# An eight-core attention block: each core owns one early and one late chunk, and branch B runs by head pairs

## The chip, the cores and the metric

The kernel runs on all 8 cores of one Trainium2 chip. Each core computes 128 of the 1024 tokens of the output. The metric is the device time in microseconds of the slowest core. There is no traffic between cores: each reads the whole input and the weights from memory and projects the keys and values of all tokens itself.

## The reference, cut to what matters

```python
CHUNK, SEQ = 64, 1024            # 16 chunks
h = rms_norm(x, pre_norm_g); proj = h @ w_in     # qa,ka,va,ga,cq,ckv,kr,gb,gm
# A: 8 heads of 64, 2 kv heads; chunk c reads chunks c-1 and c, ALiBi bias, a sink per head
ya = (swa_sink_attention(qa, ka, va, sinks) * silu(ga)) @ a_w_o
# B: 8 heads, 64 columns without and 32 with rotary; a query sees all keys up to the end of its own chunk
q  = rms_norm(cq) @ w_uq         # per head: q_nope (64), q_rope (32)
kv = rms_norm(ckv) @ w_ukv       # per head: k_nope (64), v (64); k_rope (32) shared by the heads
s  = (q_nope k_nope + rope(q_rope) rope(kr)) * 96**-0.5
s  = where(key < (query // CHUNK + 1) * CHUNK, s, -1e30)
yb = ((softmax(s) @ v) * silu(gb)) @ b_w_o
merged = sigmoid(gm0) * ya + sigmoid(gm1) * yb
x + rms_norm(merged @ w_out, post_norm_g)
```

All is in float32. The kernel makes each product of three: every operand is split into a high part that TensorE takes in one pass (type fp32r) and the rest, and high x high, high x low and low x high are added up (`product`, lines L1111 to L1113). A split is one copy on ScalarE (`split_hi`, L518; evictions from PSUM likewise) and one subtraction on VectorE (L795) or GpSimd (`split_lo`, L425).

## The kernel before

A core owns two neighbouring chunks, 2c and 2c+1, as one tile of 128 queries. The keys are ordered with the own chunks first, then chunk 2c-1, then all others.

The program of each engine is written out by hand and runs in order; semaphores tie them. In order of time:

- Latents of all tokens (L1147 to L1153, eight slices k of the model width), sums of squares by a product with ones (L1176), then the projections of the own tokens (`project`).
- Transposes of the latents, gate projection gb, branch A's scores (`sa`), the queries of B (`q`), the values of all tokens (`v`).
- Branch A's probabilities are transposed (`paT`: two units per kv head, since a core's queries see three chunks, 192 keys), the keys of B are projected per head pair p and half hf (`keys`, units `kn`), branch A's values are multiplied in (`oa`, L1317), the queries are turned (`qT`). Keys go to kT_h and kT_l, one head after the other, 96 rows each: 64 of the head and the rotary 32, which are the same for all heads and are spread by two DMAs of GpSimd.
- Branch B's loop over 8 heads h. `scores(h)` makes 128 queries x 1024 keys in two halves of 3 products with 512 columns each (L1338 to L1340; two more rows carry the mask, the other keys' scores are all computed). VectorE takes the maximum (L987), ScalarE the exponential with its row sum (L710), TensorE turns the probabilities, four transposes per half (`turn_probs`, L1116), ScalarE and VectorE evict and split them into pT (`probs_hi` L729, `probs_lo` L982), and `values(h)` (L1368) makes eight products of 256 columns, high and low side by side. Between these, TensorE works off the 16 slices of the merge gates (`merge_gates`, slices of w_gm, 6 products of 512 columns each), which need nothing of the attention. The order on TensorE is: first turn of h, half of scores(h+2), gates(2h+2), second turn, other half, gates(2h+3), values(h).
- Weights come through a ring: SyncE loads a slice of w_gm into one of 5 places when the slice five before has been used (L380), ScalarE splits it, VectorE or GpSimd makes the low part. The output weights w_ao, w_bo (OWN_SLOT) are loaded from h = 3 on into places of keys no longer used, each behind `b_s`.
- `ua_out` on VectorE (L1048, L1052) finishes branch A while head 0 runs; ScalarE's ua_h (L745) waits for its semaphore ua_mul and stands behind both evictions of head 0.
- The output part: a row sum's reciprocal goes into the gate, the gated value is split, `out_a`, `out_b`, merge, `output`, norm, store.

PSUM has 8 banks; a unit takes the next one in turn (`begin`), and `freed(unit)` is the semaphore of its eviction.

## Time and profile before

| | |
|---|---|
| three runs, median | 182.18 us (181.01 to 183.27) |
| the profiled execution | 179.88 us, its span 178.1 on the slowest core, 177.6 on the fastest |
| TensorE busy | 170.8 us, 96% of the span |
| VectorE, ScalarE, GpSimd busy | 144.3, 140.2, 75.4 us |
| granted clock, mean of core 3 | 0.990 |
| chain that ended last | TensorE 62%, VectorE 19%, DMA 7% |

Read the busy shares with care: a product's duration overlaps the next one's, so the distance from start to start is what a product costs. Only an engine that others wait for sets the time; the idle time of the others shows how much room they have.

### The profile page before, as it was taken

To read this page: it belongs to the slowest core of one execution; us is meant where nothing else is said; L and a number is where in the kernel's file an instruction comes from. 1 tells how busy PE (TensorE), PEld (TensorE's weight loads), DVE (VectorE), ACT (ScalarE), POOL (GpSimd) and SP (SyncE) were. 2 spreads that over 40 slices of the span, in tenths; PEclk is the share of its full clock that TensorE was granted. 3 is DMA by queue.
4 is the path that set the end of the run, shared out by engine and by line. 5 is a ranking of instruction groups with operands and counts; after the bars stand their busy time and mean duration, and the time that the engine had idled before them with its cause. 6 is when DMAs were issued, how large, how long until landed. Compare 5 with 4: busy or idle time off the path is not lost.

```text
span 178.1 us, 2779 instructions; the slowest of 8 cores (177.6 to 178.1 us)
## 1 busy us (share of the span) xinstructions
PE 170.8 (96%) x987; PEld 149.3 (84%) x987; DVE 144.3 (81%) x219; ACT 140.2 (79%) x238; POOL 75.4 (42%) x58
## 2 busy tenths in 40 slices
PE   7999999999999999999999999999999999999970
PEld 7999999999789889888868788888888788777960
DVE  0567999999997999999967688577677887998952
ACT  4598999669998995698899886859888989942751
POOL 0460000039005338850077087075397578773002
PEclk9999999999999999999999999999999999999995
DMA  5999999998976470999400356998999999950003
GB/s 148 244 274 252 289 310 302 340 337 270 284 247 182 103 226 5 213 251 257 168 2 0 120 158 199 225 265 277 273 269 288 290 340 345 309 191 0 4 2 118
DMA packets 12095, 37.27 MB, mean 209 GB/s; under 512 B 1792, under 2 KB 2208, under 8 KB 12080
## 3 DMA queue, kind: packets, MB, share of 16 engines
q1 hardware_dynamic: 10944, 34.87, 64.9%
q0 software_dynamic: 992, 2.21, 6.2%
q8 instruction: 8, 0.13, 0.3%
q14 instruction: 7, 0.06, 0.1%
q10 hardware_dynamic: 144, 0.00, 0.0%
HBM read 34.72 MB, written 0.52 MB: 198 GB/s over the span
## 4 chain that ended last, share of the span: by engine, by line
PE 62%; DVE 19%; DMA 7%; SPq 3%; issue 3%; ACT 2%; POOL 1%; POOLq 1%; DVEq 0%; ACTq 0%
PE ps L1111 15%; PE ps L1113 14%; PE ps L1112 14%; PE ps L1116 8%; DMA xwraw<-in_xw 7%; DVE w_l L795 6%; PE ps L1368 4%; DVE xacc L819 3%; PE ps L1340 2%; PE ps L1339 2%; PE ps L1338 2%; DVE c L844 2%; DVE xr_l L831 2%; PE ps L1317 1%; SPq L362 1%
## 5 line engine op out<-in xcount | busy, mean ns | idle before, releaser
L425 POOL TENSOR_TENSOR w_l<-raw,w_h 128x1024 fp32r<-128x1024 f32 x15 | 41.4, 2764 | 50.5 <-ACT w_h L518 49.3
L518 ACT ACTIVATE w_h<-raw 128x1024 fp32r<-128x1024 f32 (+1 forms) x39 | 38.4, 1018 | 2.5 <-PE ps L1113 1.1
L1111 PE MATMUL ps<-w_h,xo_h 128*128 128x512 f32 (+2 forms) x80 | 29.9, 374 | 0.3 <-DVE w_l L795 0.2
L795 DVE TENSOR_TENSOR w_l<-raw,w_h 128x1024 fp32r<-128x1024 f32 (+1 forms) x24 | 30.2, 1276 | 0.0
L1113 PE MATMUL ps<-w_h,xo_l 128*128 128x512 f32 (+2 forms) x80 | 29.2, 365 | 0.0
L1112 PE MATMUL ps<-w_l,xo_h 128*128 128x512 f32 (+2 forms) x72 | 26.1, 362 | 0.0
L982 DVE TENSOR_TENSOR pT<-ps,pT 128x512 fp32r<-128x512 f32 x16 | 11.0, 691 | 9.5 <-ACT pT L729 9.5
L1111 PEld LDWEIGHTS ps<-w_h,xo_h 128*128 128x128 f32 x80 | 15.1, 188 | 4.3 <-DVE w_lx L795 0.6
L1113 PEld LDWEIGHTS ps<-w_h,xo_l 128*128 128x128 f32 x80 | 15.1, 188 | 2.3
L425 POOL TENSOR_TENSOR own_l<-own_raw,own_h 128x1024 fp32r<-128x1024 f32 x6 | 14.3, 2401 | 2.9 <-DVE own_l L795 2.9
L1112 PEld LDWEIGHTS ps<-w_l,xo_h 128*128 128x128 f32 x72 | 13.6, 189 | 1.8
L729 ACT ACTIVATE pT<-ps 128x512 fp32r<-128x512 f32 x16 | 9.4, 596 | 6.6 <-PE ps L1116 6.6
L433 POOL TENSOR_TENSOR c<-c,stats 128x256 f32<-128x256 f32 x1 | 0.6, 612 | 26.5 <-DVE stats L847 26.5
L831 DVE SCALAR_TENSOR_TENSOR xr_l<-xwraw,stats,xr_h 128x768 fp32r<-128x768 f32 (+1 forms) x9 | 8.4, 929 | 3.0 <-ACT xr_h L541 2.4
L987 DVE TENSOR_REDUCE stats<-ps 128x1 f32<-128x1024 f32 x8 | 9.7, 1217 | 0.1
L1116 PE MATMUL ps<-ident,p_b 128*128 128x128 f32 x64 | 9.4, 272 | 0.0
L710 ACT ACTIVATE p_b<-ps,stats 128x1024 f32<-128x1024 f32 x8 | 8.9, 1116 | 0.5 <-DVE stats L987 0.5
L1368 PEld LDWEIGHTS ps<-pT,v_hl 128*128 128x128 f32 x64 | 8.7, 189 | 0.7
L1368 PE MATMUL ps<-pT,v_hl 128*128 128x256 f32 x64 | 9.0, 283 | 0.0
L819 DVE TENSOR_TENSOR xacc<-xacc,xsq 128x1024 f32<-128x1024 f32 x7 | 8.6, 1222 | 0.1
L1116 PEld LDWEIGHTS ps<-ident,p_b 128*128 128x128 f32 x64 | 7.6, 140 | 1.1
L541 ACT ACTIVATE xr_h<-xwraw,stats 128x768 fp32r<-128x768 f32 (+1 forms) x8 | 7.1, 890 | 1.6 <-DMA xwraw<-in_xw 1.5
(257 smaller groups left out, 472.8 us busy)
## 6 DMA issues: line engine op xcount, KB each, us to landing
raw<-in_w_gm SPq DMA_DIRECT2D x16, 512.0 KB, 6.1
xwraw<-in_xw SPq DMA_DIRECT2D x7, 384.0 KB, 9.6
raw<-in_w_out SPq DMA_DIRECT2D x5, 512.0 KB, 7.9
xwraw<-in_xw SPq DMA_DIRECT2D x8, 272.0 KB, 8.3
raw<-in_w_gb SPq DMA_DIRECT2D x4, 512.0 KB, 7.7
own_raw<-in_w_ao SPq DMA_DIRECT2D x4, 512.0 KB, 8.0
own_raw<-in_w_bo SPq DMA_DIRECT2D x4, 512.0 KB, 7.1
raw<-in_w_cq SPq DMA_DIRECT2D x4, 384.0 KB, 11.2
```

The source lines that it names most:

```text
L425: pool.tensor_tensor(lo, src, hi.bitcast(f32), ALU.subtract).then_inc(lo_pool, 1)
L518: act.activation(hi, src, ACT.Copy).then_inc(hi_ready(n)[0], 1)
L795: dve.tensor_tensor(lo, src, hi.bitcast(f32), ALU.subtract).then_inc(lo_ready(n)[0], 1)
L819: dve.tensor_tensor(xacc[:, :], xacc[:, :], xsq[:, k % 2, :], ALU.add).then_inc(x_acc, 1)
L831: dve.scalar_tensor_tensor(xr_l[:, s, a:b], x_rest[:, a:b], g, xr_h[:, s, a:b].bitcast(f32), ALU.mult, ALU.subtract)\
L982: dve.tensor_tensor(pT[:, h % 2, ts, 1, :], ps[:, turn_bank(h, half), :].rearrange("p (t q) -> p t q", q=P), pT[:, h % 2, ts, 0, :].bitcas ...
L987: dve.tensor_reduce(nmax_b[:, h:h + 1], ps[:, 2 * (h % 2):2 * (h % 2) + 2, :].rearrange("p b c -> p (b c)"), AX.X, ALU.max, negate=True).t ...
L1111: mm(out, l_h, r_h, start=first, stop=False)
L1112: mm(out, l_h, r_l, start=False, stop=False)
L1113: return mm(out, l_l, r_h, start=False, stop=last)
L1116: return nc.tensor.transpose(out, src, ident[0:src.shape[0], 0:src.shape[0]])
L1368: ins = mm(ps[:, 6 + p % 2, e * 2 * P:(e + 1) * 2 * P], values_of(t)[:, p, 2 * e:2 * e + 2, :].rearrange("p s d -> p (s d)"), pT[:, e, t, ...
```

## The change

Core c owns chunk c and chunk c+8. For chunk c all visible keys lie in the first half of the key order, so its queries (called X) are multiplied with 512 keys; chunk c+8 (Y) with all 1024. A block of 128 rows is now two heads of a pair p with 64 queries each. The queries without rotary are laid out block-diagonally over the pair (qd_h, qd_l, zeros elsewhere), so that one product with 128 rows of keys kn of both heads gives both heads' scores. The rotary parts, high and low, are stacked (q: high, high, low; k: high, low, high; 96 rows, and two of mask) so that one product replaces three. A half row of scores is 4 products of 512 columns; a pair has three of them (X, and Y's two halves). The pair's probabilities are three sets of four transposes, numbered n = 3p to 3p+2. values(p, e) has four products of 256 columns (X and Y) and four of 128 (Y only).

The keys are evicted whole (128 rows), the spreading DMAs are gone. Branch A's chunk sees 128 keys: one transposed unit per kv head instead of two, and value products of 256 columns. GpSimd clears qd_h and qd_l and makes the stacked rotary tiles q3 and k3. The order of all engines in the loop is written anew, as are the places and the load conditions of the output weights (the first two are now loaded behind w_gm 5 and w_gm 6 without a wait).

```diff
-UNITS += [("paT", g, j) for g in range(AKV) for j in range(2)]
+UNITS += [("paT", g) for g in range(AKV)]
...
-            own_after = [SLOT["w_gm", i] for i in (8, 10, 12, 14, 15, 15)] + [SLOT["w_out", i] for i in (0, 1)]
+            own_after = [SLOT["w_gm", i] for i in (5, 6, 7, 8, 12, 15, 15, 15)]
...
-                    act.activation(kT_h[0:BN, 2 * p, cs], ps[0:BN, b, :], ACT.Copy)
-                    act.activation(kT_h[0:BN, 2 * p + 1, cs], ps[BN:2 * BN, b, :], ACT.Copy).then_inc(unit_hi, 1)
+                    act.activation(kn_h[:, p, cs], ps[:, b, :], ACT.Copy).then_inc(unit_hi, 1)
...
             splits("w_gm", 3, 4)
-            b_exps(0)
+            exp_x(0)
+            exp_y(0)
             splits("w_gm", 4, 5)
-            for h in range(BH - 1):
-                if h % 2 == 1:
-                    gm_copy(h // 2)
-                probs_hi(h, 0)
-                b_exps(h + 1)
-                if h == 0:
-                    splits("w_gm", 5, 6)
-                probs_hi(h, 1)
-                if h == 0:
+            for p in range(NPAIR - 1):
+                probs_hi(3 * p)
+                if p == 0:
                     act.wait_ge(ua_mul, 1)
                     act.activation(ua_h[:, :, :], u_a[:, :, :], ACT.Copy).then_inc(ua_hi, 1)
-                else:
-                    for n in ahead(h, AHEAD):
-                        split_hi(n)
-                if h in EARLY_HI:
-                    split_hi(OWN_SLOT[EARLY_HI[h]])
+                splits("w_gm", 4 * p + 5, 4 * p + 6)
+                exp_x(p + 1)
+                splits("w_gm", 4 * p + 6, 4 * p + 7)
+                probs_hi(3 * p + 1)
+                probs_hi(3 * p + 2)
+                gm_copy(p)
+                if p:
+                    split_hi(OWN_SLOT[2 * p - 2])
+                splits("w_gm", 4 * p + 7, 4 * p + 8)
+                exp_y(p + 1)
+                if p < 2:
+                    splits("w_gm", 4 * p + 8, 4 * p + 9)
+                if p:
+                    split_hi(OWN_SLOT[2 * p - 1])
...
+            for p in range(NPAIR - 1):
+                probs_lo(3 * p)
+                if p == 0:
                     ua_out()
+                max_x(p + 1)
+                if p:
+                    values_sum(p - 1)
+                if p == 0:
                     dve.wait_ge(ua_hi, 1)
                     dve.tensor_tensor(ua_l[:, :, :], u_a[:, :, :], ua_h[:, :, :].bitcast(f32), ALU.subtract).then_inc(ua_lo, 1)
+                if p == 2:
+                    gate_rows()
+                probs_lo(3 * p + 1)
+                probs_lo(3 * p + 2)
+                splits("w_gm", 4 * p + 5, 4 * p + 7)
+                max_y(p + 1)
+                splits("w_gm", 4 * p + 7, 4 * p + (9 if p < 2 else 8))
...
+            def scores(p, c, half):
+                out, ks = ps[:, 1 + half if c else 0, :], slice(half * W, (half + 1) * W)
+                mm(out, qr_s[0:3 * BR + 2, p, c, :, :].rearrange("k e q -> k (e q)"), kr_s[0:3 * BR + 2, ks], start=True, stop=False)
+                return product(out, qd_h[:, p, c, :], qd_l[:, p, c, :], kn_h[:, p, ks], kn_l[:, p, ks], False, True)
...
+                pe.wait_ge(b_pTl, 3 * p + 3)
+                qs = slice(HALF * e, HALF * (e + 1))
                 for t in range(TT):
+                    l = values_of(t)[:, p, 2 * e:2 * e + 2, :].rearrange("p s d -> p (s d)")
+                    if t < HT:
+                        ins = mm(ps[:, PV_BANK[p], e * 2 * P:(e + 1) * 2 * P], l, pT[:, 0:2, t, :, qs],
+                                 start=(t == 0), stop=(t == HT - 1), skip_group_check=True)
+                    else:
+                        ins = mm(ps[:, PV_BANK[p], e * 2 * P + P:(e + 1) * 2 * P], l, pT[:, 2, t - HT, :, qs],
+                                 start=False, stop=(t == TT - 1), skip_group_check=True)
...
+            for p in range(NPAIR - 1):
+                turn_probs(3 * p)
+                scores_x(p + 1)
+                merge_gates(4 * p + 2)
+                turn_probs(3 * p + 1)
+                turn_probs(3 * p + 2)
+                merge_gates(4 * p + 3)
+                scores_y(p + 1)
...
+                values(p, 0)
+                merge_gates(4 * p + 4)
...
+                values(p, 1)
+                merge_gates(4 * p + 5)
```

## Rows read from the trace of the kernel before

**Rows 1.** The page, part 1: busy us (share of the span) and instructions
```profile
PE 170.8 (96%) x987; PEld 149.3 (84%) x987; DVE 144.3 (81%) x219; ACT 140.2 (79%) x238; POOL 75.4 (42%) x58
```

**Rows 2.** Who waited for whom, TensorE: us in total, times, longest
```profile
PE ps L1111 <- POOL w_l L425: 0.3, 1, 0.3
PE ps L1111 <- DVE w_l L795: 0.2, 1, 0.2
```

**Rows 3.** Busy by stretch: us, then each engine's busy us (instructions), clock, DMA, GB/s
```profile
122.50:128.50 6.00, 6.00 (x36) 5.18 (x35) 3.64 (x5) 4.76 (x8) 3.27 (x2) 1.00 0.90 257
```

**Rows 4.** The chain that ended last: start us, us, what
```profile
82.11 1.75 PE ps L1116 x16
...
89.78 2.46 PE ps L1317 x8
...
104.92 0.24 PE ps L1338
...
109.55 0.94 PE ps L1368 x8
110.48 0.44 PE ps L1116 x4
...
135.60 0.43 PE ps L1111
...
141.30 0.50 PE ps L1111
```

**Rows 5.** Timeline of TensorE: start us, us, engine, line, operation, tiles, count
```profile
2.75 2.55 PE L1132 MATMUL ps<-warm 128*128 128x128 f32 x11
5.00 0.85 PE L1147 MATMUL ps<-wb_h,xo_h 128*128 128x288 f32 x2
5.64 0.85 PE L1150 MATMUL ps<-wb_l,xo_h 128*128 128x288 f32 x2
...
27.72 0.95 PE L1150 MATMUL ps<-wb_l,xr_h 128*128 128x288 f32 x6
28.51 0.95 PE L1153 MATMUL ps<-wb_h,xr_l 128*128 128x288 f32 x6
...
32.50 1.84 PE L1176 MATMUL ps<-ones,xacc 128*128 128x1 f32 x16
34.20 0.36 PE L1111 MATMUL ps<-w_h,xo_h 128*128 128x256 f32 x1
```

**Rows 6.** Groups of instructions, VectorE: count, busy us, mean ns, idle before
```profile
L987 DVE TENSOR_REDUCE stats<-ps 128x1 f32<-128x1024 f32 x8 | 9.7, 1217 | 0.1
L961 DVE TENSOR_TENSOR kT_l<-ps,kT_h 64x512 fp32r<-64x512 f32 x8 | 5.5, 693 | 0.1
```

**Rows 7.** Timeline of ScalarE in head 0, columns as in rows 5
```profile
104.10 1.06 ACT L518 ACTIVATE w_h<-raw 128x1024 fp32r<-128x1024 f32 x1 [0.21 <-DMA raw<-in_w_gm]
105.06 0.58 ACT L729 ACTIVATE pT<-ps 128x512 fp32r<-128x512 f32 x1
105.54 1.11 ACT L710 ACTIVATE p_b<-ps,stats 128x1024 f32<-128x1024 f32 x1
106.54 0.20 ACT L710 ACTIVATION_READ_ACCUMULATOR p_b<-ps,stats 128x1 f32 x1
```

**Rows 8.** Timeline of VectorE in head 0
```profile
106.28 1.40 DVE L1048 TENSOR_TENSOR u_a<-ps,u_a 64x512 f32<-64x512 f32 x2
107.72 0.69 DVE L1052 TENSOR_TENSOR u_a<-u_a,gT_a 128x512 f32<-128x512 f32 x1
```

**Rows 9.** Loads into raw: the one at 104.5, then all from 80 to 150
```profile
DMA to landing us min/median/max: 4.3/4.3/4.3
...
DMA to landing us min/median/max: 4.1/6.1/8.5
```

**Rows 10.** Busy by stretch behind the last product, columns as in rows 3
```profile
173.00:174.00 1.00, 0.00 (x0) 0.00 (x0) 0.78 (x3) 0.68 (x4) 0.00 (x0) 1.00 0.00 0
174.00:175.00 1.00, 0.00 (x0) 0.00 (x0) 0.73 (x1) 0.27 (x1) 0.59 (x1) 0.76 0.00 0
```

More of the change, by code:

```diff
@@ L1174, in _ @@
                     pe.wait_ge(x_acc, KD - 1)
[L1175 to L1176 removed]
+                    for u in range(TT + 1):
+                        first = u * P if u < TT else HALF
+                        ins = mm(ps[:, bank(("b", t)), CB + u:CB + u + 1], xacc[:, first:first + P], ones[:, 0:1], start=True, stop=True)
                 end(ins)
```

526 lines of the change are left out of this document (265 added, 261 removed).

## The prediction

> **What bounds the kernel now.** I read the page's busy shares first, then TensorE's waits, then the stage table, then the chain of waits, and last the timelines of ScalarE and VectorE around the first attention rounds. TensorE is busy 170.8 of 178.1 us [rows 1]. After its start-up it waits twice, 0.3 and 0.2 us [rows 2]. In the attention loop a head takes 6.00 us, all busy [rows 3]. The reader should see a kernel paced by one in-order stream of products: time is won by shortening this stream, and lost wherever the other engines miss the moment at which it asks. ScalarE is 79% busy and VectorE 81% [rows 1], so the second thing happens easily.
>
> The prices are distances between starts in the chain of waits, since busy durations overlap [rows 4]: four transposes 0.44 us (0.109 each), a product of 512 columns 0.23, of 256 columns 0.94 / 8 = 0.118. One head is 8 transposes, 6 score products, 12 gate products and 8 value products: 0.87 + 1.40 + 2.80 + 0.94 = 6.01 us, which is the 6.00 of the stage table, so these prices can be trusted for the new loop.
>
> **The change on TensorE, before the loop.** The probabilities of branch A need 8 transposes instead of 16: half of 1.75 us, -0.87 [rows 4]. Queries need 4 + 8 transposes instead of 8: 4 x 0.109 = +0.44. Branch A's value products go from eight of 512 columns in 2.46 us to eight of 256. At 0.12 they are 0.96 us; the old ones took 0.31 each where 0.23 is usual, some pause per wait, and I keep 0.2 for it: 1.2 us, -1.3 (bounds 0.96 and 8 x 0.22, so -1.5 to -0.7). The ninth sum of squares adds two records of 0.106 us, 1.70 / 16 [rows 5]: +0.2. Together -1.5 us. The scores' 48 products stay 48: 16 half rows times 3 become 12 times 4. Projections, keys, values, gates and the output part keep their products.
>
> **In the loop.** Transposes go from 64 to 48: 16 x 0.109 = -1.74. Values go from 64 products of 256 columns to 32 of 256 and 32 of 128. No row has such a product with 128 columns. From below it is half of a 256-column one, 0.059 (-1.9 us in all); from above it costs as one with 512, 0.23 (+3.6). The nearest rows are the sums of squares, one column wide with a full load of weights, at 0.106 [rows 5], and the transposes, 128 wide, at 0.109: loading weights seems to hold the pace there, and I take 0.107: 32 x 0.011 = -0.35. The Trainium skill, "TensorE: Matmul & The Clock Gate", Back-to-back issue gap, gives about 81 ns sustained for 128 columns with their weight loads; by it this term would be about -1.2 us and the whole sum 0.8 lower. The nearest rows here disagree with it by a quarter, and I keep the rows. The late weights of before (0.43 and 0.50 us where a product takes 0.23, [rows 4]) sit at the old loop's end, whose order is replaced: -0.4. The loop gives -2.5, and TensorE in all -4.0 us.
>
> **The other engines** lose work too: on VectorE 8 evictions of keys (0.69 each), 4 of probabilities, and half of four maxima (1.22 each) [rows 6]; on ScalarE 8 of keys and 4 of probabilities, 0.58 each [rows 7]. Added are 8 small operations on branch A's scores and four reciprocals, about 2 us on VectorE, under branch A's value projections, where TensorE has work. GpSimd loses the two copies that spread the rotary key and gains two clears and two small splits; its results are asked for only several us later. All this frees engines off the path and counts nothing. What counts is order. For the numbers below: a split of weights takes ScalarE 1.0 us per start, an eviction 0.5 (0.6 until it ends), an exponential of 512 about 0.7 with its sum read, half of one of 1024 plus its 0.2 [rows 7].
>
> **A new wait in round p = 0.** After the first transposes ScalarE now does: evict them, *wait for ua_mul*, ua_h, split w_gm 5, exp_x(1), split w_gm 6, evict the second and third set. Before, ua_h stood behind both evictions. ua_mul comes from VectorE after it has done the low part: two sums 1.40 and one product 0.69 [rows 8]. Shift before by -1.5: the first turn ends at 104.92 - 1.5 = 103.4 [rows 4]. w_gm 4 lands at 104.1 - 1.5 = 102.6 and is split until 103.55; eviction 103.55, low part 104.15, sums 104.75, ua_mul 106.85, ua_h 106.9, w_gm 5 at 107.4, exp_x(1) 108.4, w_gm 6 at 109.1, evictions 110.1 and 110.6, last low part 111.2 to 111.9. TensorE has from 103.4 only scores_x 0.93, gates 1.4, two turns 0.87, gates 1.4 and scores_y 1.87 before values(0,0) asks: 109.9. A stall of 2.0 us; everything behind it on TensorE, gates and the next turn, waits with it. If w_gm 6 lands late, since two slices of the output weights now load beside it, up to 1 us more.
>
> **A wait for a transfer in p = 1 and 2.** w_gm 4p+6 may load only when gates(4p+1), the last work of the round before, is done, and its split now stands *ahead* of two evictions that the same round's values need. Chain: issue 0.1, landing L, split 1.0, evictions 0.5 + 0.6, low part 0.7 = L + 2.9. TensorE has 0.44 + 0.93 + 1.4 + 0.87 + 1.4 + 1.87 = 6.9 us of work between. Stall = L - 4.0 per round. Before, L was 4.3 for a slice with one other in flight, and 6.1 in the median of 18 [rows 9]. In these rounds one other slice is issued 2.3 us earlier and none right behind, as in the 4.3 row; I take 4.5, 0.5 us each, 1.0 together. By the Trainium skill, "DMA: Bandwidth & Descriptors", Anatomy of one DMA, 512 KB would land in an estimated 2.0 + 1.2 = 3.2 us and this wait would be nil; the shortest landing in the rows is 4.1, and they decide.
>
> **Sum.** -4.0 + 2.0 + 1.0 = -1.0 us. The profiled execution took 179.88 us (span 178.1 and 1.8 around it); it becomes 178.9. The median of the three runs is 182.18, so I forecast 181.2. The end behind values(3,1) keeps its order: its sum, gate and low part still hide under out_a(1) and out_b(0).
>
> **Rivals.**
> 1. *No new wait counts* (20%): the loads land by 4.0 us and TensorE's other bubbles or looser starts absorb the first wait: -4.0, 178.2 us. For it: VectorE and ScalarE lose some nine us each. Against: the waits above follow from program order, not from load.
> 2. *The weight loads decide, slower* (12%): L at the median 6.1 gives 2.1 + 2.1, and w_gm 6 one more us: -4.0 + 3.0 + 4.2 = +3.2, 185.4 us. With the first stall at 2.0 the gain is gone from L = 5.0 on. For it: the slices with an output-weight slice beside them. Against: [rows 9], the 4.3 us.
> 3. *Narrow products cost as wide ones* (6%): 32 x (0.23 - 0.107) = +3.9 on the forecast, 185.1 us.
> 4. *The clock falls in the first stall* (7%): TensorE does nothing from 173.0 on, and the granted clock still reads 1.00 up to 174.0 and 0.76 in the next microsecond [rows 10]; a stall of 2 us comes close to that. The price: the first products of 288 columns start 0.32 us apart at 5.00, later ones 0.79 / 6 = 0.13 [rows 5], and TensorE needed from 2.75 to about 8 us to come from the one pace to the other, some 5 us of work at half pace or less: about +2.5, 183.7 us. The Trainium skill's page on TensorE says, in its Part 1, that an idle array falls back to half clock; the rows here agree for the end of the kernel.
> The forecast has 55%, with a range of its own of 179.6 to 183.0 (L from 4.1 to 5.2, the bounds of branch A's products, and the runs' spread of 1 us).
>
> **How the numbers follow.** 2% is 3.6 us, about what a measurement of this kernel tells from no change. Faster by that is below 178.5: most of rival 1 and a sliver of the forecast, 0.18. Slower is above 185.8: part of rivals 2 and 3, 0.07. Within: 0.75. The range takes in the forecast, most of rival 1, rival 4 and the near half of rival 2: 177.8 to 184.4.
>
> **What would show it.** Right: a round of the loop in about 11.5 us plus its stall (before 12.0); one gap on TensorE ahead of the first values product, ended by VectorE's low part of pT, near 2 us; ScalarE idle before ua_h until VectorE; gaps near 0.5 us in the next two rounds with ScalarE waiting for w_gm loads. 48 p_b transposes at 0.109 and 128-column products at 0.107 start to start. Scores begin 1.5 us earlier. Wrong: no gap, or a gap of over 3 us, or a granted clock under 1 in the loop, or the narrow products at over 0.15 us.

## The result, and the profile after

The changed kernel takes 189.85 us in the median of five runs (187.10 to 198.69); the kernel before, run beside it, 182.08. The ratio is 1.0365, 95% interval 1.0311 to 1.042: slower by 3.7%, where the forecast said 181.2 us and gave "slower" 7%. That ratio, like those below, is taken from the runs free of the chip's slower state, here without the longest (198.69 us, with a mean granted clock of 0.81 to 0.91 on the cores of one die) and the one of 190.45 us, so it is not the ratio of the two medians. Repeated later beside other kernels it was 1.0415 (1.0371 to 1.0459). The profiled execution is the one of 190.45 us (span 188.7 us); both dies show the same median span, 185.6.

The page of the changed kernel, part 1 and the clock of part 2, to be held against [rows 1]:

```profile
PE 173.4 (92%) x969; PEld 152.5 (81%) x969; DVE 135.1 (72%) x217; ACT 130.3 (69%) x226; POOL 72.6 (39%) x57
...
PEclk9999999979999999799999999669999999999998
```

VectorE lost 9.2 us of work and ScalarE 9.9, as the diff says. TensorE executes 18 instructions fewer and is *longer* busy. Two things are new: it is idle 15 us and not 7, and its clock has notches. Who waited for whom, TensorE of core 1 from 46 us on, against [rows 2]:

```profile
PE ps L1425 <- DVE pT L1006: 4.8, 2, 4.1
PE ps L1155 <- DVE w_l L825: 1.8, 1, 1.8
PE ps L1155 <- POOL own_l L444: 1.0, 1, 1.0
PE ps L1160 <- DVE pT L1006: 0.6, 1, 0.6
```

Two waits of 0.5 us together have become 8.2 us. The second and the third (the low part of a slice of w_uq, and of an output weight) were in no term of the forecast's sum, and the largest was priced too low. The stretches with their granted clock (columns as in [rows 3]), first behind the sums of squares and behind the wait at 73 us, then around the wait at 119 us:

```profile
36.00:38.00 2.00, 2.00 (x15) 2.00 (x15) 1.97 (x7) 0.30 (x1) 0.00 (x0) 0.78 0.92 295
38.00:40.00 2.00, 2.00 (x11) 2.00 (x11) 1.51 (x3) 0.00 (x0) 1.80 (x3) 0.50 0.25 100
40.00:42.00 2.00, 2.00 (x17) 2.00 (x16) 0.57 (x1) 1.46 (x4) 1.92 (x5) 0.87 0.00 0
72.00:74.00 2.00, 0.65 (x4) 0.65 (x5) 1.97 (x3) 0.00 (x0) 1.76 (x3) 1.00 0.00 0
74.00:76.00 2.00, 2.00 (x7) 1.55 (x6) 1.93 (x6) 0.39 (x1) 1.83 (x5) 0.67 0.03 8
76.00:78.00 2.00, 2.00 (x6) 1.56 (x5) 1.88 (x7) 0.60 (x1) 1.78 (x5) 0.50 0.00 0
```

```profile
114.00:118.00 4.00, 1.45 (x7) 0.83 (x5) 0.00 (x0) 2.26 (x5) 2.37 (x1) 1.00 1.01 240
118.00:120.00 2.00, 0.41 (x2) 0.44 (x3) 1.84 (x3) 1.19 (x3) 0.00 (x0) 0.76 0.92 303
120.00:122.00 2.00, 2.00 (x10) 1.90 (x10) 1.71 (x2) 1.31 (x2) 0.64 (x1) 0.50 0.98 369
122.00:124.00 2.00, 2.00 (x7) 1.52 (x5) 0.00 (x0) 0.95 (x2) 1.73 (x1) 0.50 0.60 246
124.00:126.00 2.00, 2.00 (x10) 1.97 (x9) 0.61 (x1) 1.06 (x1) 0.00 (x0) 0.53 0.28 55
```

TensorE's clock falls to 0.50, its lower level of 1.2 GHz, after each of these and comes back some microseconds later. At 0.50 products of 512 columns start 0.43 us apart (122.29, 122.72, 123.14 on core 1), at 1.00 0.23 us: this is the busy time that grew.

For the sum over the kernel I take the first starts on TensorE from the timelines of all eight cores and their means, in us. "Falls" counts the cores on which the clock goes to 0.50 behind the sums of squares, behind the w_uq wait (w_uq are the weights of the two products that make the queries q), and around the first values product. The last four columns are experiments told below.

| stretch of TensorE | before | after | uv | order | fill | final |
|---|---|---|---|---|---|---|
| first product of keys and values A at | 33.9 | 34.9 | 34.6 | 34.4 | 34.6 | 35.0 |
| from there to branch A's scores | 30.6 | 32.3 | 32.5 | 32.4 | 32.2 | 31.3 |
| to branch B's first scores | 33.7 | 34.4 | 31.6 | 33.9 | 34.2 | 31.7 |
| to the last product | 73.7 | 78.2 | 78.3 | 75.3 | 76.9 | 72.8 |
| of that, first scores to first values | 10.8 | 15.6 | 15.9 | 13.1 | 15.8 | 12.4 |
| of that, out_a(0) to the merged rows | 11.0 | 12.9 | 12.9 | 12.9 | 12.9 | 11.6 |
| falls of the clock | 0, 0, 0 | 6, 5, 8 | 5, 0, 8 | 2, 4, 0 | 4, 5, 0 | 2, 0, 0 |

The sum is 171.9 before and 179.8 after, 7.9 us. The loss has four places that the experiments take up: ahead of branch A's scores 1.7; from there to branch B's scores 0.7, where the forecast had about 1.7 of gain; the first round; and the tail, 1.9. A fifth, 1.0 us ahead of the first product of keys and values A, stays in every variant; 0.2 of it are the two products more, the rest was not looked into. With no wait in it, the stretch from the first scores to the first values takes 12.4 us in the new order ("final", the same on all eight cores), so of its 15.6 us 3.2 are loss. One fall more stands further down in "order" (125.7 us, one core) and in "uv" (143.8 us, one core).

**The place nobody had looked at.** Timelines of VectorE and GpSimd around 70 us on core 1:

```profile
68.16 0.94 DVE L825 TENSOR_TENSOR w_l<-raw,w_h 128x768 fp32r<-128x768 f32 x1
69.03 1.40 DVE L934 SCALAR_TENSOR_TENSOR ckvT_l<-ps,stats,ckvT_h 128x512 fp32r<-128x512 f32 x2
70.35 2.95 DVE L825 TENSOR_TENSOR w_l<-raw,w_h 128x768 fp32r<-128x768 f32 x1
```

```profile
70.11 2.37 POOL L444 TENSOR_TENSOR w_l<-raw,w_h 128x1024 fp32r<-128x1024 f32 x1 [3.54 <-ACT w_h L530]
```

The same subtraction takes 0.94 us at 68.16 and 2.95 at 70.35. It begins 0.24 us after GpSimd's and ends 0.82 after that one ends. The kernel before had the same pair (core 1; all eight cores have it in this order, VectorE ahead by 0.05 to 0.07 us):

```profile
66.88 0.94 DVE L795 TENSOR_TENSOR w_l<-raw,w_h 128x768 fp32r<-128x768 f32 x1
```

```profile
66.93 3.15 POOL L425 TENSOR_TENSOR w_l<-raw,w_h 128x1024 fp32r<-128x1024 f32 x1 [3.73 <-ACT w_h L518]
```

There VectorE came first by 0.05 us; GpSimd took 3.15 instead of 2.37, and TensorE noticed nothing. In the changed kernel GpSimd is first on all eight cores, by 0.2 us on six and by 0.7 to 0.8 on two. The near tie, decided the other way, costs TensorE a wait of 1.8 us on the six, with a fall of the clock behind it on five, and of 0.9 on the two. The Trainium skill, "SBUF — State Buffer", section "SBUF: two separate sides", states that a VectorE operation with two inputs in SBUF and a GpSimd operation share a pair of ports as an exclusive lock, so that whichever starts first holds it for its whole instruction. By that rule the second one should end its own duration after the first one has ended, and to within 0.12 us it does: before, VectorE ends at 67.82, and 2.37 later is 70.19 where GpSimd ended at 70.08; after, GpSimd ends at 72.48, and 0.94 later is 73.42 where VectorE ended at 73.30.

Two more such meetings stand ahead of branch A's scores, with GpSimd's low parts of w_gb 0 and w_gb 3 (weights of the gate projection gb). VectorE's operations there, first core 3 of the changed kernel, then core 3 of the kernel before:

```profile
53.78 4.30 DVE L893 TENSOR_SCALAR c<-c,stats 128x256 f32<-128x256 f32 x8
60.09 4.55 DVE L825 TENSOR_TENSOR w_l<-raw,w_h 128x1024 fp32r<-128x1024 f32 x2
```

```profile
53.12 2.19 DVE L863 TENSOR_SCALAR c<-c,stats 128x256 f32<-128x256 f32 x8
58.69 2.36 DVE L795 TENSOR_TENSOR w_l<-raw,w_h 128x1024 fp32r<-128x1024 f32 x2
```

GpSimd's splits begin at 55.29 and 60.86 in the changed kernel, at 55.05 and 60.63 in the kernel before. There the first meets only the end of the normalisations c, and the second comes when VectorE's last split of the pair is already running. In the changed kernel both come in the middle of VectorE's work, VectorE is late, and TensorE waits 1.41 us for w_gb. This is so on the two cores whose clock did not fall behind the sums of squares; on the other six TensorE comes 1.5 us later, and there is no such wait. So the 1.7 us of this stretch are a fall on six cores and a collision on two.

**The first round.** ScalarE and TensorE of core 1:

```profile
109.21 0.59 ACT L755 ACTIVATE pT<-ps 128x512 fp32r<-128x512 f32 x1
112.60 0.63 ACT L765 ACTIVATE ua_h<-u_a 128x512 fp32r<-128x512 f32 x1 [2.80 <-DVE u_a L1093]
113.14 1.04 ACT L530 ACTIVATE w_h<-raw 128x1024 fp32r<-128x1024 f32 x1
...
116.58 1.06 ACT L530 ACTIVATE w_h<-raw 128x1024 fp32r<-128x1024 f32 x1 [1.74 <-DMA raw<-in_w_gm]
117.55 1.07 ACT L755 ACTIVATE pT<-ps 128x512 fp32r<-128x512 f32 x2
```

```profile
119.59 1.19 PE L1425 MATMUL ps<-pT,v_hl 128*128 128x256 f32 x4 [4.14 <-DVE pT L1006]
120.58 0.95 PE L1428 MATMUL ps<-pT,v_hl 128*128 128x128 f32 x4
...
134.06 0.74 PE L1425 MATMUL ps<-pT,v_hl 128*128 128x256 f32 x4
134.64 0.56 PE L1428 MATMUL ps<-pT,v_hl 128*128 128x128 f32 x4
135.03 0.45 PE L1155 MATMUL ps<-w_h,xo_h 128*128 128x512 f32 x1
```

The chain is the forecast's, link by link, plus 1.74 us for the transfer of w_gm 6. The wait is 2.3 to 4.1 us over the cores. ScalarE's wait for ua_mul is 2.80 us on all eight; where w_gm 6 is on time (three cores) TensorE waits 2.3 to 2.5 us, on the five others 2.4 us and what ScalarE waits for w_gm 6. The order makes 2.3 us or a little more, the late slice up to 1.7. In the second round, at full clock, four narrow products take 135.03 - 134.64 = 0.39 us, 0.098 each.

### The profile page after: what moved, and what is told of

Read it like the earlier page. It is cut to its first block, busy times and chain, and to the rows that moved or that the text cites. A ratio compares the mean times of both kernels' runs of the same rounds, so it can differ in the third digit from the quotient of the medians.

```text
span 188.7 us, 2717 instructions; the slowest of 8 cores (182.6 to 188.7 us)
## 1 busy us (share of the span) xinstructions
PE 173.4 (92%) x969; PEld 152.5 (81%) x969; DVE 135.1 (72%) x217; ACT 130.3 (69%) x226; POOL 72.6 (39%) x57
## 4 chain that ended last, share of the span: by engine, by line
PE 63%; DVE 14%; DMA 8%; ACT 5%; issue 4%; POOL 3%; POOLq 0%; ACTq 0%
PE ps L1155 15%; PE ps L1156 14%; PE ps L1157 14%; DMA raw<-in_w_gm 6%; DVE w_l L825 5%; PE ps L1191 4%; PE ps L1194 4%; PE ps L1197 4%; POOL own_l L444 3%; DVE pT L1006 3%; PE ps L1160 3%; DMA stats<-in_g_pre 2%; ACT w_h L530 2%; PE ps L1425 2%; DVE ckvT_l L934 1%
## 5 line engine op out<-in xcount | busy, mean ns | idle before, releaser
L444 POOL TENSOR_TENSOR w_l<-raw,w_h 128x1024 fp32r<-128x1024 f32 x15 | 36.7, 2452 | 61.7 <-ACT w_h L530 61.7
L825 DVE TENSOR_TENSOR w_l<-raw,w_h 128x1024 fp32r<-128x1024 f32 (+1 forms) x24 | 33.4, 1407 | 9.2 <-ACT w_h L530 9.2
L1006 DVE TENSOR_TENSOR pT<-ps,pT 128x512 fp32r<-128x512 f32 x12 | 7.9, 686 | 11.0 <-ACT pT L755 11.0
L1425 PE MATMUL ps<-pT,v_hl 128*128 128x256 f32 x32 | 6.4, 329 | 4.8 <-DVE pT L1006 4.8
L1425 PEld LDWEIGHTS ps<-pT,v_hl 128*128 128x128 f32 x32 | 5.4, 223 | 6.3 <-issue 5.6
L755 ACT ACTIVATE pT<-ps 128x512 fp32r<-128x512 f32 x12 | 6.7, 593 | 3.8 <-PE ps L1160 3.8
L985 DVE TENSOR_TENSOR kn_l<-ps,kn_h 128x512 fp32r<-128x512 f32 x8 | 5.4, 689 | 4.4 <-ACT kn_h L688 4.4
L855 DVE SCALAR_TENSOR_TENSOR xo_l<-xwraw,stats,xo_h 128x256 fp32r<-128x256 f32 x8 | 3.8, 479 | 6.4 <-ACT xo_h L546 6.3
L530 ACT ACTIVATE own_h<-own_raw 128x1024 fp32r<-128x1024 f32 x8 | 8.3, 1067 | 0.0
L559 ACT ACTIVATE xsq<-xwraw 128x1024 f32<-128x1024 f32 x7 | 7.3, 1050 | 0.4 <-DVE xacc L849 0.4
```

The lines of the kernel that those rows point to most:

```text
L444: pool.tensor_tensor(lo, src, hi.bitcast(f32), ALU.subtract).then_inc(lo_pool, 1)
L530: act.activation(hi, src, ACT.Copy).then_inc(hi_ready(n)[0], 1)
L825: dve.tensor_tensor(lo, src, hi.bitcast(f32), ALU.subtract).then_inc(lo_ready(n)[0], 1)
L1006: dve.tensor_tensor(pT[:, n % 3, :, 1, :], ps[:, turn_bank(n), :].rearrange("p (t q) -> p t q", q=P), pT[:, n % 3, :, 0, :].bitcast(f32), ...
L1425: ins = mm(ps[:, PV_BANK[p], e * 2 * P:(e + 1) * 2 * P], l, pT[:, 0:2, t, :, qs], start=(t == 0), stop=(t == HT - 1), skip_group_check=True)
```

## The experiments

Times are ratios to the kernel before, run beside each; the durations are from one profiled execution each.

**Fill the first stall.** Ahead of values(0, 0):

```
                    for i in range(14):
                        ins = mm(ps[:, 7, :], own_tile(i % KD)[0], kn_h[:, 0, 0:W], start=True, stop=True)
```

> The changed kernel with 14 idle-filling products of 512 columns (14 x 0.23 = 3.2 us) on TensorE, into a free bank, right ahead of the first values product, where TensorE stood still for 2.3 to 4.1 us; nothing else is changed. Theory A (the stall itself and the fall of the clock behind it are two losses): the granted clock stays at 1.00 in the stretch 118 to 128 us, four value products of 256 columns take 0.47 us there, not 0.9, and the time falls by about 2 us, from a ratio of 1.036 over the kernel before to about 1.025; on cores with a stall under 3.2 us the filler costs up to 0.9 us of that. Theory B (the slow products behind the stall come from something else, contention of data or late inputs): they stay slow and the time stays or grows by up to 1 us, ratio 1.036 to 1.042.

Ratio 1.0354 (1.03 to 1.0409). The clock does what theory A says (core 1):

```profile
116.00:118.00 2.00, 1.57 (x10) 1.07 (x9) 1.93 (x3) 1.10 (x3) 0.00 (x0) 1.00 1.05 334
118.00:120.00 2.00, 2.00 (x14) 1.76 (x13) 1.62 (x2) 1.40 (x2) 0.57 (x1) 1.00 0.96 363
120.00:122.00 2.00, 2.00 (x14) 1.79 (x13) 0.13 (x1) 1.83 (x3) 1.84 (x1) 1.00 1.04 328
```

None of eight cores falls where all eight did, and the stretch from the first values to the last two sets of transposes is 32.2 us instead of 33.7: the fall behind the stall costs 1.5 us. The time did not follow: expected was 1.025, and against 1.0365 and 1.0415 for the changed kernel, each good to half a per cent, neither no gain nor the 1.3 us (0.7%) that the mean stretch shows can be ruled out. The filler proves the clock's part in the trace, not in the time.

**Order in the first round.** ua_h and w_gm 4p+6 behind the evictions on ScalarE, the maximum ahead of branch A's sums on VectorE:

```
-                if p == 0: (wait ua_mul; ua_h)
                 splits("w_gm", 4 * p + 5, 4 * p + 6)
                 exp_x(p + 1)
-                splits("w_gm", 4 * p + 6, 4 * p + 7)
                 probs_hi(3 * p + 1)
                 probs_hi(3 * p + 2)
+                if p == 0: (wait ua_mul; ua_h)
+                splits("w_gm", 4 * p + 6, 4 * p + 7)
```

> The changed kernel with another order in the attention rounds. ScalarE: in round p = 0 the copy ua_h stands behind both evictions of probabilities, and in every round the split of w_gm 4p+6 stands behind them too. VectorE: the maximum of the next scores ahead of branch A's sums and product, the low part of ua behind the low parts of the probabilities. Theory A (the program order on ScalarE makes the first stall, the fall of the clock is its consequence): no gap over 0.5 us ahead of the first values product, granted clock 1.00 throughout the loop, gaps of 0.6 us of the later rounds gone too; time down by 4.1 (stall on the slowest core) + 2.5 (clock) = 6 us at most, 4 at least: ratio 1.036 down to 1.005 to 1.015. Theory B (ScalarE and VectorE simply have too much work in the first round, the order only moves the wait): a gap of over 1.5 us shows at another product of the same round, ratio over 1.025.

Ratio 1.0256 (1.0184 to 1.0327). Of the big stall 0.0 to 1.4 us are left over the cores, and first scores to first values fall from 15.6 to 13.1 us. But only 2.9 of the 4 to 6 us came: on six of eight cores a new wait of 1.0 to 1.9 us stands in the next round, ahead of its third set of transposes. Core 0:

```profile
122.12 0.60 PE L1160 MATMUL ps<-ident,p_b 128*128 128x128 f32 x4
124.47 0.63 PE L1160 MATMUL ps<-ident,p_b 128*128 128x128 f32 x4 [1.75 <-DVE pT L1006]
```

ScalarE had waited for w_gm 8 ahead of the first eviction of that round, and VectorE's low part of w_gm 8 (122.50 to 123.7) stood ahead of the low part of the probabilities. Theory A holds for the stall, theory B for the rest.

**GpSimd behind VectorE at w_uq 2.** One line ahead of GpSimd's low part of w_uv:

```
+            pool.wait_ge(*lo_ready(SLOT["w_uq", 2]))
             split_lo(SLOT["w_uv", 0])
```

> The changed kernel where GpSimd waits for VectorE's low part of w_uq slice 2 before it starts the low part of w_uv. Theory A (the two engines' element-wise operations on SBUF exclude each other, and in the changed kernel GpSimd comes first by 0.2 us): VectorE's low part of w_uq 2 takes 0.94 us, not 2.95, TensorE's wait of 1.8 us in the product of q with w_uq is gone, and branch A's scores, values and all behind start about 1.8 us earlier; w_uv's low part ends about 1 us later than now but still before the values product asks; ratio 1.036 to about 1.026. Theory B (VectorE's operation is late for its own inputs or slow for its addresses): it still takes over 2 us, the wait stays, ratio 1.036.

Ratio 1.0272 (1.0212 to 1.0331): 0.9% for one wait that waits for nothing TensorE needs. The two engines on core 1, first VectorE, then GpSimd:

```profile
69.13 0.94 DVE L826 TENSOR_TENSOR w_l<-raw,w_h 128x768 fp32r<-128x768 f32 x1
69.99 0.68 DVE L906 SCALAR_TENSOR_TENSOR gb<-gb,ps 128x512 f32<-128x512 f32 x1
70.71 2.12 DVE L941 TENSOR_SCALAR gb<-gb,stats 128x512 f32<-128x512 f32 x1
```

```profile
70.15 2.39 POOL L444 TENSOR_TENSOR w_l<-raw,w_h 128x1024 fp32r<-128x1024 f32 x1 [4.81 <-DVE w_l L826]
```

The split is back at 0.94 us; now the scaling of gb, for which TensorE does not wait here, takes 2.12 us instead of 0.72 (both its source and its output are in SBUF), while the operation just ahead of it, with one of its two sources in PSUM, runs in 0.68 beside GpSimd. No clock falls at 74 us, and the two products of q take 3.2 us on all cores instead of 4.3 to 6.8. From branch A's scores to branch B's: 31.6 us, 2.1 less than *before*. This is the gain the forecast had promised.

**The low part of w_bo 0 earlier on VectorE**, ahead of the last row sums:

> The changed kernel with VectorE's low part of w_bo 0 moved from behind the last low part of probabilities to ahead of the last row sums, where VectorE is idle for 1.3 us. GpSimd waits for it before its last four low parts of output weights. Theory A: GpSimd starts these four at about 153 us instead of 158, TensorE's wait of 1.0 us ahead of out_a(3) goes, and the stretch from out_a(0) to the first transpose of the merged rows is 11.9 us or less instead of 12.9; ratio 1.036 to 1.030. Theory B (the tail is bound by the sequence merge, transposes and evictions): out_a(3) starts earlier but the transposes of the merged rows do not, ratio 1.036.

Ratio 1.0435 (1.0368 to 1.0502): not faster, if anything slower. out_a(0) to the merged rows is 11.6 us instead of 12.9 on every core, as expected, but the stretch from the first scores to out_a(0) is 52.7 us in the mean instead of 51.6, which takes most of it back. One place where this happens (core 2):

```profile
147.50 3.01 DVE L825 TENSOR_TENSOR own_l<-own_raw,own_h 128x1024 fp32r<-128x1024 f32 x1
```

GpSimd's split of w_gm 15 had begun at 147.04. VectorE stood 3.01 us instead of 1.2 in a place where the low parts of the last round queue behind it. Neither theory had that.

**Four runs at another clock.** The next four kernels met a chip on which the clock went down at 12 to 16 us and stayed (core 4 of the gated kernel):

```profile
12.00:16.00 4.00, 4.00 (x30) 4.00 (x30) 3.56 (x6) 4.00 (x7) 0.06 (x1) 0.90 0.99 319
16.00:20.00 4.00, 4.00 (x29) 4.00 (x28) 3.69 (x6) 4.00 (x7) 0.00 (x0) 0.81 1.00 322
```

0.81 is between the two levels; the kernel before took 198.53 us there. The first kernel has eight sums of squares instead of nine (it leaves out the one over the core's own queries, so its output is not the reference's), the second has GpSimd's splits gated at three places, the third of which is the wait shown above for w_uq 2:

```
+            pool.wait_ge(c_norm, TT)
             split_lo(POOL_LO[0])            # w_gb 0
+            pool.wait_ge(*lo_ready(SLOT["w_gb", 2]))
             split_lo(POOL_LO[1])            # w_gb 3
```

> The changed kernel with eight sums of squares again instead of nine (16 records of 0.106 us instead of 18); the ninth, the one over the core's own queries, is left out and the first tile's stands in its place, so the output is not the reference's. In the five profiles so far of kernels with nine sums, the granted clock fell to 0.50 behind them in 22 of 40 cores, around 34 to 39 us, and the stretch from the first product of keys and values A to that of cq took 7.3 us there and 5.8 elsewhere. Theory A (the added two narrow products tip the clock): no core of this profile falls, as on none of the eight cores of the kernel before. Theory B (it is the moment, not the number): about half of the cores fall again. Either way the whole time hardly moves (within 0.5% of 1.036), because the cores that fell reached branch A's scores 31.9 us behind those first products and most of those that did not needed 33.1.

> The changed kernel where GpSimd starts its splits of weights only when VectorE is through with what it would collide with: the low part of w_gb 0 behind the eight normalisations of the latents, that of w_gb 3 behind VectorE's low part of w_gb 2, that of w_uv behind VectorE's low part of w_uq 2. Theory A (VectorE and GpSimd exclude each other on SBUF, and which of them comes first has changed at all three places): from the first product of keys and values A to the scores of branch A 30.8 us on every core without a fallen clock (now 33.1 or 31.9, before 30.6); no wait over 0.5 us in the gate of B; the two q products in 3.1 us; ratio from 1.036 to 1.015 to 1.022. Theory B (only w_uq 2 matters, the rest hides under TensorE's work): the ratio of the kernel with that one edit, 1.027, stays.

The third reorders the whole round, the fourth has the loads of the first four output weights later, `own_after` (8, 9, 10, 11, ...) instead of (5, 6, 7, 8, ...):

> The changed kernel with the attention rounds' order such that no eviction of probabilities, and no low part of them, stands behind a split that waits for a transfer issued in the same round: ScalarE evicts the first set, does the exponential, splits w_gm 4p+4, evicts the other two, then ua_h, w_gm 4p+5, the gate, w_gm 4p+6, 4p+7; VectorE in the same order. Theory A (what is left of the loop's waits after the reordering of ua_h, 1.7 us before the third transposes of round 1 and 0.5 to 0.9 us in the others, comes from late weights standing in the queue ahead of the evictions): all those waits under 0.4 us, from the first scores to the end 73.5 to 74 us against 75.6 in the mean there and 78.2 in the changed kernel; ratio 1.036 to 1.008 to 1.015. Theory B (the transfers themselves are the bound): the waits move to the products of the merge gates, the stretch stays at 75.5 us or more, ratio 1.022 or more.

> The changed kernel with the loads of the first four slices of the output weights issued behind w_gm 8 to 11 instead of 5 to 8. Theory A (the output weights beside them make w_gm 5, 6 and 7 late): ScalarE's waits for transfers ahead of w_gm 6 and 7 (1.7 and 1.0 us on core 1) shrink by 0.5 to 1 us, the first stall from 2.3 to 4.1 us down to 2 to 3, the clock falls on fewer cores, ratio 1.036 to 1.028. Theory B (loads of w_gm are late by their own latency and their free buffers): nothing moves, ratio 1.036, or the output weights come late and cost something in round 1 or 2.

Ratios 1.0002 (0.9968 to 1.0035), 0.9983 (0.9961 to 1.0004), 1.0002 (0.9987 to 1.0017); the fourth took 198.82 us against 198.53. None of these ratios can be read as an answer to its question on time. What they show together is larger: the kernel with one sum left out, but otherwise the changed one, is level with the kernel before. At a TensorE slower by a fifth the w_uq wait is gone (3.6 us for q on all 32 cores), and the first stall of the first kernel is 1.3 and 1.7 us on cores 0 and 5. In some of these executions two or more cores kept the full clock (mean over 0.96), and there the loss is back: their spans are 180.9 and 184.9 us in the first kernel, 177.7 to 180.7 in the second, 183.8 to 186.6 in the third and 184.1 to 187.6 in the fourth, against 177.1 to 179.6 in the kernel before; the cores at 0.81 took 192 to 197 us in all of them. These are two to fourteen cores each, beside slower ones, so their differences among the variants say little, but later loads of the output weights alone bring nothing there either. So it is the clock and not the chip that hides the loss: it exists only where TensorE is fast enough to arrive early. The changed kernel itself was not run at this clock.

Two of the questions got an answer in the traces. With 16 narrow products the clock fell to 0.50 behind the sums on six of eight cores: the fall does not need the two that were added, theory B, at least at 0.81. And the reordered round moved its wait to the last one: VectorE's low part of w_gm 14, started 0.1 us behind GpSimd's of w_gm 15, took 3.40 us ahead of the last maximum, and the clock fell there on seven cores.

**The changed kernel again, all remedies, and a half-way version**, at full clock:

> The changed kernel itself, unaltered, beside the two below. The last four kernels met a chip on which the granted clock stayed at 0.81 from 14 us on, where the kernel before took 198.5 us and variants with all but one part of the change took as long as it (ratio 1.000). Theory A (the loss is made of the other engines' lateness, which a slower TensorE hides): if the clock is 0.81 again, the changed kernel stands at 1.000 to 1.005 there; at a full clock it stands at 1.036 again. Theory B (a difference of the chips that has nothing to do with TensorE's pace): 1.02 or more at a clock of 0.81.

> The changed kernel with all remedies: GpSimd's splits gated as before the front part (w_gb 0, w_gb 3, w_uv), ScalarE's and VectorE's order in the rounds with no eviction behind a late split, VectorE's maximum of the second scores ahead of its low part of w_gm 4p+6, the last rounds' first low part ahead of the sum of values, the low part of w_bo 0 on GpSimd ahead of the four others instead of on VectorE, and the loads of the output weights behind w_gm 8 to 11. Theory A (what the change saves on TensorE, 4 us by the forecast's own sum, is there once no engine keeps it waiting): faster than the kernel before by 2 to 4 us at a full clock, ratio 0.98 to 0.99, no wait over 0.5 us on TensorE and no fall of the clock behind 40 us. Theory B (some of the waits come from the amount of work and only move): ratio 1.000 to 1.015.

> The changed kernel with GpSimd's gated splits, the later loads of output weights and the first reordering alone (ua_h and w_gm 4p+6 behind the evictions, the maximum ahead of branch A's sums); w_gm 4p+4 and 4p+8 and the tail stay. Theory A: between the changed kernel and the one with all remedies, 1.005 to 1.015 at a full clock, with waits of 1 to 2 us left ahead of the third transposes of round 1 and 1.0 us ahead of the last products of branch A. Theory B (the rest of the remedies do nothing): the same time as with all remedies, within 0.3%.

Ratios 1.0415 (1.0371 to 1.0459), 0.9997 (0.9962 to 1.0032), 1.0214 (1.0176 to 1.0252). With all remedies the 4% are gone. From the first scores to the end it takes 73.7 us, and the q wait, the first stall and the wait in the tail are gone on all cores. It is not faster than before: the new order made two waits, 1.05 us for the gate's rows (2.00 us on VectorE beside GpSimd's w_gm 13, 0.56 alone) and 0.75 ahead of the tail. The half-way version keeps w_gm 4p+8 ahead of the next round's evictions; ahead of the third round's last transposes TensorE waits 3.2 to 3.6 us, where the reordering alone waited up to 1.9 in the second round, and the clock falls behind it on six cores. Whether the earlier arrival of TensorE or the later loads made it grow, this run does not separate.

**Refinements of it**, each with its own question: the gate's rows earlier on VectorE (first), eight filler products of 192 columns among the sums (second), the loads of output weights back in their place (third), and the order of the rounds alone in the changed kernel (fourth):

> The kernel with all remedies, with two of its own new waits taken out: VectorE's gating of B's rows (2.00 us beside GpSimd's low part of w_gm 13, 0.56 alone) ahead of the second and third low parts of probabilities of round 2, so that the transposes of the gate need not wait 1.05 us, and the sum of values of round 2 again ahead of the low part of the fourth round's first set, so that the wait of 0.75 us ahead of the tail goes. Theory A: both go and nothing takes their place, from the first scores to the end 71.8 us in place of 73.3 (the kernel before 73.9), ratio 0.988 to 0.994. Theory B: the work only moves, ratio 0.997 to 1.003.

> The kernel above with eight more products of 192 columns on TensorE, one behind each of the first eight sums of squares, into unused columns of the same bank (8 x 0.1 us = 0.8 us). Theory A (the clock falls behind the sums since 18 products of one column give the array little work): no core's clock falls at 34 to 40 us, where 5 of 8 did with all remedies; the stretch from the first product of keys and values A to that of cq takes 5.8 us on all cores; the slowest core gains 1.4 and pays 0.8, so the time goes down by 0 to 0.6 us against the kernel above. Theory B (the fall has another origin, the waits for the last squares ahead of the sums): about half of the cores still fall, and the time goes up by 0.8 us, 0.4%.

> The first kernel of this call without the later loads of the output weights: they are issued behind w_gm 5, 6, 7, 8 as in the changed kernel. Theory A (they delay w_gm 5 to 8): ScalarE's waits for transfers in rounds 0 and 1 grow by 0.5 to 1.5 us, a wait of over 0.5 us appears on TensorE ahead of the products of the merge gates or of values, ratio 0.3 to 0.8% above the first kernel of this call. Theory B (with no eviction behind the splits a late weight hides): the same time within 0.3%.

> The changed kernel with the order in the rounds alone as in the first kernel of this call; GpSimd's splits, the loads of output weights and the low part of w_bo 0 are as in the changed kernel. Theory A (the rounds' order is the larger part of the loss): from the first scores to the end 73.5 to 74.5 us against 78.2 in the changed kernel, the front part as in the changed kernel (3 us longer than before on the slowest cores), the last wait of 1.0 us stays; ratio 1.012 to 1.020. Theory B (GpSimd's collisions are the larger part): ratio 1.025 or more.

Ratios 1.0116 (1.008 to 1.0151), 1.015 (1.0111 to 1.0189), 1.0021 (0.9994 to 1.0049) and 1.0403 (1.0344 to 1.0462).

The first was meant to be an improvement on 0.9997 and came out at 1.0116. VectorE and GpSimd of core 1:

```profile
133.29 0.56 DVE L1051 TENSOR_TENSOR gb<-gb,stats 128x384 f32<-128x384 f32 x1
133.77 1.28 DVE L1009 TENSOR_TENSOR pT<-ps,pT 128x512 fp32r<-128x512 f32 x2
134.96 3.35 DVE L828 TENSOR_TENSOR w_l<-raw,w_h 128x1024 fp32r<-128x1024 f32 x1
```

```profile
134.86 2.37 POOL L444 TENSOR_TENSOR w_l<-raw,w_h 128x1024 fp32r<-128x1024 f32 x1 [2.81 <-ACT w_h L533]
```

The gate's rows are out of the collision (0.56 us), and the low part of w_gm 12 is in it, by 0.10 us; TensorE waits 2.16 us for it, and the clock falls on seven cores. The fillers among the sums do not help: four of eight cores still fall, theory B. Later loads of output weights are worse here than early ones (1.0116 against 1.0021), so theory A, that the early ones delay w_gm, is refuted. The order alone gives 75.2 us from first scores to the end in its trace, above theory A's 73.5 to 74.5 and below the changed kernel's 78.2. Its four runs are 184.6, 187.5, 188.6 and 190.0 us. The shortest, the profiled one, is 1.019 of the kernel before, within theory A's range; the other three are 1.034 to 1.048, as theory B has it, and the ratio of 1.0403 does not describe the shortest. What the order alone is worth stays open.

**Keep VectorE's SBUF work off GpSimd's in the third round**, loads in their place; and the first all-remedies kernel with the loads in their place:

```
                 if p == 2:
                     gate_rows()            # ahead of the low parts of probabilities
                 probs_lo(3 * p + 1); probs_lo(3 * p + 2)
                 ...
                 if p:
                     splits("w_gm", 4 * p + 4, 4 * p + 5)
                 if p == 2:
                     values_sum(1)          # reads PSUM
                 max_y(p + 1)
```

> All remedies, the output weights' loads where the changed kernel has them, and in round 2 an order on VectorE by which nothing that it reads and writes in SBUF meets GpSimd's low part of w_gm 13: the gating of B's rows ahead of the low parts of probabilities, the low part of w_gm 12 right behind them, the sum of values of round 1 behind that. Theory A (collisions are the last missing term): no wait over 0.7 us on TensorE from the first scores on, that stretch in 72 us or less (before 73.9, the changed kernel 78.2), ratio 0.985 to 0.993, the saving of the change at last. Theory B: another wait takes their place, ratio 0.997 or more.

> The first kernel with all remedies (ratio 1.000) with the loads of the output weights behind w_gm 5 to 8 as in the changed kernel instead of 8 to 11. By what the last pair of runs showed (1.012 with the later loads, 1.002 without): no wait ahead of the third transposes of round 2 (0.6 us there), ratio 0.992 to 0.998. If the loads do not matter by themselves, 1.000.

Ratios 0.995 (0.9926 to 0.9975) and 0.9974 (0.9946 to 1.0002). The first is faster than the kernel before by 0.5%, a small gain, but its whole interval lies below 1 (medians 180.52 us and 181.36), and 4 to 4.5% under the changed kernel's ratios. It is short of its own forecast of 0.985 to 0.993. Against the first all-remedies kernel the loads' place alone makes 0.9974 of 0.9997, within the intervals. Its waits on core 3, the shortest span (174.7 us):

```profile
PE ps L1161 <- DVE w_l L828: 1.1, 1, 1.1
PE ps L1166 <- DVE pT L1009: 0.8, 1, 0.8
PE ps L1161 <- POOL w_l L444: 0.2, 1, 0.2
```

The 1.1 us are once more a collision: on core 1 the low part of w_gm 14 begins at 136.37, 0.20 us behind GpSimd's at 136.17, and takes 3.27 us.

## Why the prediction was wrong

**TensorE's sum, -4.0 us: right, on the small side.** Where nothing disturbs it, branch A's scores to branch B's take 31.6 to 31.7 us against 33.7, 2.0 less where the terms of that stretch gave 1.7. From there to the end core 3 of the final version needs 72.1 us with 1.9 us of waits in it, so 70.2 against 73.7, 3.5 less where the loop's terms gave 2.5. The narrow product was priced 0.107 us and measured 0.098, nearer to the rows of before than to the 81 ns of the Trainium skill, "TensorE: Matmul & The Clock Gate", Back-to-back issue gap (rival 3 is out). The forecast's sum ends there, though: the 1.0 us ahead of the first product of keys and values A is in no term of it but for 0.2.

**"GpSimd's results are asked for only several us later ... all this frees engines off the path and counts nothing": this step failed.** It priced each engine's work as if engines did not touch. ScalarE's copies got shorter, GpSimd's splits came earlier, and up to three of them now start just ahead of VectorE's operations. On the cores whose clock did not fall behind the sums it is all three, on the others the one of w_uv. The rows for it were in the trace of before: a GpSimd split of 3.15 us where others took 2.4. With the w_uq pair undone 2.8 us of that stretch come back (34.4 to 31.6); with the two other pairs undone as well, from keys and values A to branch A's scores, 31.0 us on the cores whose clock did not fall, instead of 33.2. Where it fell that stretch keeps its 32 us.

**The first stall, 2.0 us: mechanism right, size too small.** It is 2.3 to 4.1 us. 0.3 us are missing in the order itself, the rest is the transfer of w_gm 6, which ScalarE awaited 1.74 us on core 1; the text had allowed "up to 1 us more" and left it out of the sum. The rounds after cost 0.0 and 1.2 us on core 1 (0.57 and 0.66), 0.6 to 1.9 together over the cores, where 1.0 was forecast; loads into raw landed in 4.5 us in the median, the L that was taken. The 3.2 us that the prediction estimates from the Trainium skill, "DMA: Bandwidth & Descriptors", Anatomy of one DMA, come from a fit for loads that GpSimd issues; these are SyncE's, and the shortest took 3.5 us. Rival 2 put 4.2 us into these rounds and is out by their 0.6 to 1.9; its third term, one more us for a late w_gm 6 in the first round, came true on five cores (0.2 to 1.7 us).

**The clock, rival 4 at 7%: came true on all eight cores.** With a stall put at 2.0 us, a late weight that could make it 3, and a fall in [rows 10] one to two microseconds after TensorE was idle at 173.0, the fall belonged to the stall's price and not into a rival of 7%. When the changed kernel was profiled again it came on seven of eight. Its price is 1.5 us by the filler experiment, not 2.5.

**"The end behind values(3,1) keeps its order": failed.** VectorE's low part of w_bo 0 now stands behind that of the last probabilities, GpSimd waits 5.1 us for it before it starts on four output weights, and TensorE waits 1.0 us for the third. Taken away it gives 1.3 of the 1.9 us of that stretch; the 0.6 us left are no more than the second values group, 0.9 us, which now stands there.

**Not foreseen and not explained:** the clock behind the sums of squares fell on none of eight cores before and on 53 of 104 in the thirteen profiles at full clock of kernels with nine sums and no filler among them. Neither 16 instead of 18 narrow products (at 0.81) nor fillers among them stopped it. The kernel before was profiled once, but the mean granted clock of each core is on record for 63 more executions of it at full clock. In the profiles a core with this one fall has a mean of 0.980 to 0.989, a core with none 0.990 to 0.998; of the 504 core values of the kernel before six are at 0.989 or less. So it is all but free of the fall, and what in the change brings it stays open. It costs 1.5 us where it stands (7.3 instead of 5.8 from keys and values A to cq), of which 1.1 are left at branch A's scores once GpSimd's splits are held back (32.1 against 31.0).

So four losses and not one, with the unexplained 1.0 us ahead of them, made 1.0365, and two of them feed each other: a wait lengthens into a fall of the clock.

## What to carry to other kernels

When a change shortens anything on one engine, list the pairs of VectorE and GpSimd operations that both work in SBUF and lie within a microsecond of each other, and ask which comes first afterwards: in each such pair the one that comes second waits for the other's end, up to 2.4 us here. Pin the order with a wait rather than leave it to a lead of 0.05 us, and put operations that read PSUM beside GpSimd's work. Price a stall on TensorE together with a fall of the clock behind it (15 of 16 first values waits of 2.3 to 4.1 us had one here, in two profiles), and put nothing that waits for a transfer ahead of work that the same round needs.

## What the hardware showed unexpectedly

- VectorE's splits from SBUF last until GpSimd's is over and then their own time, less 0.1 to 0.15 us: 0.94 becomes 2.95 us, 1.22 becomes 3.01 to 3.40, and 0.56 becomes 2.00 for a product of 128x384. The scaling of gb, 0.72 us alone, ended 0.29 us after GpSimd. Reductions out of PSUM kept their 0.85 and 1.23 us beside a GpSimd split of 132.76 to 135.96 us in the final version.
- A chip ran the whole kernel at a granted clock of 0.81 from about 14 us on, 198.5 us instead of 181.2, and hid the whole loss of 4%; in the same executions the cores that kept the full clock showed it. A comparison at one clock says little of another.
- In the half-clock stretches products of 512 columns start 0.43 us apart instead of 0.23, for some 3 to 7 us each time.
- Eight cores with one program differ in which operation comes first: GpSimd's split of w_gb 0 held up VectorE's normalisations on two cores of eight. Within one execution of the changed kernel the last product starts at 176.9 to 183.0 us over the cores, in the kernel before at 171.5 to 172.3.
